# Carrying the block states one by one through keys, right side, solve and product

**Trace summary.** How to read it: one execution, slowest core, us unless ns; L and a number is a source line. 1 busy time by engine, 2 the same in 40 slices (tenths; PEclk the granted TensorE clock), 3 DMA queues, 4 the chain that set the end, 5 groups by cost and what they waited for, 6 DMA issues and landing times. The chain is left out here.

```text
span 1260.3 us, 22751 instructions; the slowest of 8 cores (1245.3 to 1260.3 us)
## 1 busy us (share of the span) xinstructions
PE 1099.1 (87%) x9189; PEld 951.8 (76%) x9189; DVE 700.3 (56%) x1538; ACT 448.0 (36%) x1013; POOL 133.3 (11%) x141
## 2 busy tenths in 40 slices
PE   5777889999779789899898899898898978599999
PEld 2445778888578579688697797796886966499998
DVE  0770183442174766758757667677676575226750
ACT  3270212333123444545435445445345354101000
POOL 0350010000212012102102102112020010000000
PEclk9758898999897899999999989999999888598999
DMA  9976861445110000000000000000000000299964
GB/s 271 296 225 186 269 198 50 140 147 167 38 34 1 18 2 17 19 1 18 18 15 3 18 18 1 18 18 18 1 18 2 1 1 2 68 316 321 325 221 154
DMA packets 48788, 115.17 MB, mean 91 GB/s; under 512 B 2925, under 2 KB 29933, under 8 KB 47662
## 3 DMA queue, kind: packets, MB, share of 16 engines
q1 hardware_dynamic: 48686, 113.72, 28.7%
HBM read 113.19 MB, written 0.52 MB: 90 GB/s over the span
## 5 line engine op out<-in xcount | busy, mean ns | idle before, releaser
L1139 PE MATMUL dn_bank<-h_hi,dn_w_lo 128*128 128x440 f32 (+1 forms) x384 | 150.0, 391 | 0.0
L1139 PE MATMUL dn_bank<-h_hi,dn_w_hi 128*128 128x440 f32 (+1 forms) x384 | 148.5, 387 | 0.0
L1139 PE MATMUL dn_bank<-h_lo,dn_w_hi 128*128 128x440 f32 (+1 forms) x384 | 144.9, 377 | 0.0
L232 PE MATMUL ps_own<-h_attention,own_w 128*128 128x130 f32 (+1 forms) x640 | 84.5, 291 | 8.4 <-DMA own_w<-in_w_dq 5.3
L232 PEld LDWEIGHTS ps_own<-h_attention,own_w 128*128 128x128 f32 x640 | 80.7, 204 | 10.0 <-issue 9.2
L232 PE MATMUL ps_late<-h,late_w 128*128 128x130 f32 x704 | 81.8, 280 | 4.0 <-DVE h L2075 4.0
L1719 DVE TENSOR_TENSOR p_masked<-dn_bank,constants 128x448 f16<-128x448 f32 x96 | 52.2, 586 | 59.2 <-PE dn_bank L1253 59.0
L232 PEld LDWEIGHTS ps_late<-h,late_w 128*128 128x128 f32 x704 | 81.6, 196 | 4.2 <-issue 4.2
L1625 DVE SCALAR_TENSOR_TENSOR v_conv<-conv_in,vectors,v_conv 128x436 f32<-128x436 f32 (+2 forms) x96 | 78.5, 817 | 1.7
L1139 PEld LDWEIGHTS dn_bank<-h_hi,dn_w_lo 128*128 128x128 f32 x384 | 74.5, 194 | 3.2
L1139 PEld LDWEIGHTS dn_bank<-h_lo,dn_w_hi 128*128 128x128 f32 x384 | 74.1, 193 | 3.4
(11 more groups left out here) (332 smaller groups left out, 2378.2 us busy)
## 6 DMA issues: line engine op xcount, KB each, us to landing
late_w<-in_w_up SPq DMA_DIRECT2D x44, 512.0 KB, 13.1
mix_w_ada<-in_w_ada SPq DMA_DIRECT2D x16, 1024.0 KB, 12.5
down_w<-in_w_down SPq DMA_DIRECT2D x8, 1408.0 KB, 11.1
ffn_w_ada<-in_w_ada SPq DMA_DIRECT2D x8, 1024.0 KB, 7.5
dn_w_raw<-in_w_dn SPq DMA_DIRECT2D x16, 512.0 KB, 3.4
x_line<-in_xT SPq DMA_DIRECT2D x8, 853.0 KB, 18.5
own_w<-in_w_aq SPq DMA_DIRECT2D x8, 512.0 KB, 7.3
own_w<-in_w_dq SPq DMA_DIRECT2D x8, 512.0 KB, 8.6
```

What stands on the lines that cost most here:

```text
L232: mm = pe.matmul(out, w[:, k, :], x(k), start=(k == 0), stop=(k == self.kt - 1))
L1139: mm = pe.matmul(out, (w_lo if v == 2 else w_hi)[tile][:, k, :], (core.h_lo if v == 1 else core.h_hi)[:, k, t0:t0 + n], start=(k == 0 and ...
```

**Old kernel.**

- median of 3 runs: 1263.6 us (1259.25 to 1265.77)
- profiled execution: 1262.1 us, span 1260.3 us
- spans of the eight cores: 1245.3 to 1260.3 us
- busy: PE, PEld, DVE, ACT, POOL: 87%, 76%, 56%, 36%, 11%
- mean granted TensorE clock: 0.927 on the slowest core
- DVE state selection, one (L1787): 0.35 us
- start to start: filler products, chain products: about 0.20 us, about 0.22 us

**Computes.**

```python
def step(s, xs):
    u_i, w_i, qg_i, qk_i, kd_i, gl_i = xs
    v_new = u_i - jnp.einsum('bhcd,bhde->bhce', w_i, s)
    o_i = jnp.einsum('bhcd,bhde->bhce', qg_i, s) + jnp.einsum('bhij,bhje->bhie', qk_i, v_new)
    s = s * gl_i[..., None, None] + jnp.einsum('bhcd,bhce->bhde', kd_i, v_new)
    return s, o_i
```

**Change tried.** The right side of a block is now made from its state (keys times state, then VectorE), solved with `ut`, copied by ScalarE and multiplied with the decayed keys; VectorE adds the decayed state. The solved pairs `xs`, the transitions `mt` and the key copy `kr` go. `CHAIN_FILL` spreads the same 72 filler products anew, and ScalarE's work on the next head's keys moves in among the blocks.

```diff
@@ -988,7 +988,7 @@
 LEVEL_SLOTS = 3 * 5
 EVAC_LEVEL = {3: 1, 5: 2}
 
-CHAIN_FILL = [8] * 4 + [3] * LAT + [7, 6, 6]
+CHAIN_FILL = [4, 4, 4, 3, 3] + [2] * (3 * LAT) + [4, 4, 4]
 NPIECE = len(PIECES)
 CONV_K = [(0, p, t) for p in range(NPIECE) for t in range(TAPS)]
 CONV_V = [(1, p, t) for p in range(NPIECE) for t in range(TAPS)]
@@ -1025,11 +1025,8 @@
-        xs = nc.alloc_sbuf_tensor_at("solved", [P, LAT, 2, P], F32, offset=core.here())
...
-        mt = nc.alloc_sbuf_tensor_at("transition_t", [P, LAT, P], F32, offset=core.here())
...
-        kr = sb("k_tok_to_state", [P, LAT, P])
...
+        carry = sb("decay_switched", [P, 2, LAT])
...
@@ -1376,9 +1373,9 @@
         def places(step):
             return [(lane, 2 * step + lane, u) for lane, u in enumerate(LANES[step])]
 
-        def block_state(u):
-
-            return bank[2 + u % 2][:, 0:P]
+        def block_bank(u, n):
+
+            return bank[2 + u % 2][:, n * P:(n + 1) * P]
 
         def intra(u):
             return {U_AF: qkd[:, 0, :], U_BF: qkd[:, 1, :], U_AB: qkd_t[:, 0, :], U_BB: qkd_t[:, 1, :]}[u]
@@ -1420,59 +1417,44 @@
                         pe.matmul(bank[2 + lane][:, 0:P], core.q_dn[:, h, q0:q0 + P], state_ready(pe, h, i), start=True, stop=True)
                         pe.matmul(bank[2 + lane][:, P:2 * P], intra(u), wv[:, lane, :], start=True, stop=True).then_inc(od, 1)
 
-            def solve_blocks(n):
-                for u in range(2 * n, min(2 * n + 2, LAT)):
-                    at = u % 2 * 2 * P
-                    pe.matmul(bank[X_BANK[n]][:, at:at + P], ut[:, u, :], vh[:, u, :], start=True, stop=True)
-                    mm = pe.matmul(bank[X_BANK[n]][:, at + P:at + 2 * P], ut[:, u, :], kr[:, u, :], start=True, stop=True)
-                mm.then_inc(xsd, 1)
-
-            def transitions(first, last, b):
-                for u in range(first, last):
-                    mm = pe.matmul(bank[b][:, (u - first) * P:(u - first + 1) * P], xs[:, u, 1, :], kd[:, u, :], start=True, stop=True)
-                mm.then_inc(mtd, 1)
             solve(0)
-            for n in range(3):
-                solve_blocks(n)
+            filler(0)
             to_state(0)
-            filler(0)
+            filler(1)
             from_state(1)
-
-            pe.wait_ge(xca, h * 2 + 1)
-            solve_blocks(3)
-            filler(1)
+            filler(2)
             solve(1)
-            pe.wait_ge(xcv, h * 2 + 1)
-            transitions(0, 4, 3)
+            filler(3)
             to_state(1)
-            filler(2)
-            pe.wait_ge(xca, h * 2 + 2)
-            pe.wait_ge(xcv, h * 2 + 2)
-            transitions(4, LAT, 7)
-            filler(3)
-            pe.wait_ge(mtc, h * 2 + 2)
+            filler(4)
             for u in range(LAT):
 
+                pe.wait_ge(sel, h * 8 + u + 1)
                 if u:
                     pe.wait_ge(accd, h * 8 + u)
-                pe.matmul(block_state(u), kd[:, u, :], xs[:, u, 0, :], start=True, stop=False)
-                pe.wait_ge(sel, h * 8 + u + 1)
-                pe.matmul(block_state(u), mt[:, u, :], s_in[:, u % 2, :], start=False, stop=True).then_inc(msd, 1)
-                filler(4 + u)
+                pe.matmul(block_bank(u, 0), chunk(kn, u), s_in[:, u % 2, :], start=True, stop=True).then_inc(bks, 1)
+                filler(5 + 3 * u)
+                pe.wait_ge(brd, h * LAT + u + 1)
+                pe.matmul(block_bank(u, 1), ut[:, u, :], r[:, u % 2, :], start=True, stop=True).then_inc(bxd, 1)
+                filler(6 + 3 * u)
+                pe.wait_ge(bwd, h * LAT + u + 1)
+                pe.matmul(block_bank(u, 2), kd[:, u, :], wv[:, u % 2, :], start=True, stop=True).then_inc(msd, 1)
+                filler(7 + 3 * u)
+            last = 5 + 3 * LAT
             from_state(2)
             if fill:
                 pe_sums(pe, h + 1)
             solve(2)
-            filler(4 + LAT)
+            filler(last)
             to_state(2)
             if fill:
                 pe_key_rows(pe, h + 1, 0)
             from_state(3)
-            filler(5 + LAT)
+            filler(last + 1)
             if fill:
                 pe_key_rows(pe, h + 1, 1)
             solve(3)
-            filler(6 + LAT)
+            filler(last + 2)
             if fill:
                 pe_key_rows(pe, h + 1, 2)
             to_state(3)
@@ -1571,28 +1553,46 @@
                     act.wait_ge(xrd, h * NLANE + i + 1)
                     act.activation(wv[:, lane, :], bank[lane][:, P:2 * P], ACT.Copy, scale=col[:, K_KAP, h, u:u + 1]).then_inc(wd, 1)
 
-            def blocks_solved(n):
-                act.wait_ge(xsd, h * 4 + n + 1)
-                act.activation(xs[:, 2 * n:2 * n + 2, :, :].rearrange("p u two n -> p (u two n)"), bank[X_BANK[n]][:, :], ACT.Copy).then_inc(xca, 1)
+            def switched(first, last):
+                for k in range(first, last):
+                    act.activation(sws[:, k, :], s0[:, 1, :], ACT.Copy, scale=split[:, S_SW + k:S_SW + k + 1]).then_inc(swd, 1)
+
+            def silu_k(p):
+                a, b = PIECES[p]
+                act.wait_ge(cvk, (h + 1) * len(CONV_K) + (p + 1) * TAPS)
+                act.activation(k_n[(h + 1) % 2][:, a:b], k_n[(h + 1) % 2][:, a:b], ACT.Silu).then_inc(silk, 1)
+
+            def square_k(p):
+                a, b = PIECES[p]
+                act.wait_ge(cvk, (h + 2) * len(CONV_K))
+                act.wait_ge(silk, (h + 1) * NPIECE + p + 1)
+                act.activation(sq[:, a:b], k_n[(h + 1) % 2][:, a:b], ACT.Square).then_inc(sqd, 1)
 
             def from_entry(step):
                 for lane, i, u in places(step):
                     act.wait_ge(od, h * 4 + i - 3)
                     act.activation(o_s[:, lane, :], bank[2 + lane][:, 0:P], ACT.Copy, scale=col[:, K_GE, h, u:u + 1]).then_inc(osd, 1)
             solved(0)
-            blocks_solved(0)
-            blocks_solved(2)
             solved(1)
 
             act.wait_ge(stt, h * NSTATE + 4)
             if h:
                 act.wait_ge(sel, h * 8)
-            for k in range(LAT + 1):
-                act.activation(sws[:, k, :], s0[:, 1, :], ACT.Copy, scale=split[:, S_SW + k:S_SW + k + 1]).then_inc(swd, 1)
+            switched(0, 2)
+            for u in range(LAT):
+                act.wait_ge(bxd, h * LAT + u + 1)
+                act.activation(wv[:, u % 2, :], block_bank(u, 1), ACT.Copy).then_inc(bwd, 1)
+                if u == 0:
+                    switched(2, 5)
+                elif u == 4:
+                    switched(5, LAT + 1)
+                if fill and u == 1:
+                    act_evacuate(act, h + 1, 3)
+                if fill and u in (1, 2, 3):
+                    silu_k(u - 1)
+                if fill and u in (3, 4, 5):
+                    square_k(u - 3)
             if fill:
-                act_evacuate(act, h + 1, 3)
-                act_silu_k(act, h + 1)
-                act_square_k(act, h + 1)
                 act_evacuate(act, h + 1, 4)
                 act_root_k(act, h + 1)
             solved(2)
@@ -1667,9 +1667,6 @@
 
             for kb, first, u0, u1 in TOK_OPS:
                 dve.wait_ge(ktd, h * 3 + kb + 1)
-                n = min(u1, LAT) - u0
-                if n > 0:
-                    dve.tensor_tensor(kr[:, u0:u0 + n, :], quad(kb, n), spread(col, u0, u0 + n, K_RSC, h), ALU.mult)
                 dve.tensor_tensor(kd[:, u0:u1, :], quad(kb, first + u1 - u0)[:, first:, :], spread(col, u0, u1, K_REST, h), ALU.mult).then_inc(kdd, 1)
             if h:
                 dve_o_scale(dve, h - 1)
@@ -1748,11 +1745,6 @@
                     for op in ops:
                         dve_conv(dve, h + 1, *op)
 
-            def blocks_solved(n):
-                a, b = 2 * n, min(2 * n + 2, LAT)
-                dve.wait_ge(xsd, h * 4 + n + 1)
-                dve.tensor_copy(xs[:, a:b, :, :].rearrange("p u two n -> p (u two n)"), bank[X_BANK[n]][:, 0:(b - a) * 2 * P]).then_inc(xcv, 1)
-
             def right_side(step):
                 for lane, i, u in places(step):
                     dve.wait_ge(ksd, h * NSTATE + i - 1)
@@ -1769,47 +1761,52 @@
                         dve.scalar_tensor_tensor(out=state_out(i), in0=state_ready(dve, h, i), scalar=col[:, K_TOT, h, u:u + 1], in1=src,
                                                  op0=ALU.mult, op1=ALU.add).then_inc(stt, 1)
 
-            def transitions(n, first, last, b):
-                dve.wait_ge(mtd, h * 2 + n + 1)
-                for u in range(first, last):
-                    ins = dve.scalar_tensor_tensor(out=mt[:, u, :], in0=mats[:, C_ID, :], scalar=col[:, K_TOT, h, u:u + 1],
-                                                   in1=bank[b][:, (u - first) * P:(u - first + 1) * P], op0=ALU.mult, op1=ALU.add)
-                ins.then_inc(mtc, 1)
-
-            def select(k):
-
-                if k:
-                    dve.wait_ge(msd, h * LAT + k)
-                else:
-                    dve.wait_ge(stt, h * NSTATE + 3)
```

(59 more changed lines are left out.)

**Predicted.** TensorE was taken to bound the stretch before, three dependent hops a block after; per head 12.0 - 6.1 - 1.2 = +4.7 us, seven heads +33, last head +13, sum +46: 1309 us, range 1286 to 1332, slower 0.93.

**Outcome.** Run time went up by 4.0%.

The kernel takes 1314.97 us (median of 4 runs, 1314.68 to 1315.10) against 1264.68 us before (median of 4): ratio 1.0405, 95% interval 1.0366 to 1.0445. It is 50.3 us slower; about 46 us had been forecast. The profiled execution has a span of 1313.2 us on its slowest core, number 7. Some executions, whatever the kernel, run a few per cent longer with a lower granted clock on the cores of one die; the ratios given here are of the others.

A forecast was written before the change was run, and what follows sets the result against it.

The forecast's parts named there:

- the chain of dependent hops: Blocks of a head with filler: each becomes three dependent hops, about 2.8 us, seven take 19.7 us in place of 7.75.
- Filler does not cover a hop: Blocks with filler: two filler products and one chain product occupy about 0.6 us of a 0.93 us hop, cannot cover it.
- The hop's price: Blocks with filler: bare hop 0.93 us at full clock, hop over ScalarE 0.95, so about 2.8 us a block.
- What the change gives back: Around the blocks with filler: about 7.3 us of 13.4 remain ahead (6.1 less); 7 fillers fewer after give back 1.2.
- The clock in heads with filler: Heads with filler: clock need not fall; it stayed at 1.00 with TensorE busy 9.13 of 13.30 us.
- The last head: Head without filler, mostly half clock: 7 x 3.7 - 8.7 = +17 us, less about 4 ahead of its chain: +13.
- The sum: Whole kernel: +4.7 us per head, +33 over seven heads, +13 in the last, +46 us in all.
- The way in which the time might have ended lower: Chain hops hide under filler as before, TensorE's 3.1 us per head counts: 1245 us; faster 0.04, the same 0.03.

**Why the prediction was right, and where it was off.**

**The main cause is the chain of dependent hops.** Each block became three round trips between TensorE and another engine. They take 0.93, 0.86 and 0.93 us, 2.72 us a block, where before one hop was hidden under three fillers and two products in 1.04 us. A head's blocks went from 7.75 to 20.2 us, 87.1 us over the seven heads with filler. When one of the three dependences was taken out, by giving the last product the right side in place of the solved and copied one, and all work was kept, a block fell to 2.09 us, the blocks of all eight heads by 25.5 us, and the kernel's ratio to the kernel before from 1.0405 to 1.0169.

**Filler does not cover a hop.** The forecast said that two fillers and a chain product, 0.6 us, cannot cover 0.93 us. They did not: weight loads filled 54% of the blocks' time after, 89% before. With three fillers to a hop the blocks took the same 20.2 us, so 21 further products were free there: filler uses the time of a hop, and does not shorten the chain.

**The hop's price.** A block was put at 2.8 us and seven at 19.7. The steady block is 2.72: the hop over VectorE took the 0.93 us read from the last head before, and the hop over ScalarE 0.86 and not 0.95, since this copy takes 0.28 us where the scaled one, from which 0.95 was put, takes 0.37. The sum was low all the same, 20.2 us: five blocks of 2.72, one of 3.62, and a last one of 2.98 that also waits for the update of `acc`. The 0.90 us more of the fifth block were not foreseen, nor the 0.26 of the last. ScalarE made three state copies behind the fifth block's copy, and VectorE waited 1.23 us for the first. Made three blocks earlier, they let that block take 2.72 us, and seven heads' blocks fell by 6.3 us.

**What the change gives back.** Ahead of the blocks 7.3 us of 13.4 were to remain; 6.83 did. After the blocks 1.2 us a head were to be saved by seven fillers fewer. At the same clock that is what came (13.88 to 12.68 us at 1.00, 15.47 to 14.28 at a mean of 0.89 and 0.88), but only 4.0 us in all in place of 8.4. In this stretch the clock falls to 1.2 GHz for a while in some heads, and did so more often: over eight cores and seven heads it stayed at 1.00 in 32 of 56 stretches before and in 14 after (mean 98.6 us where seven times 12.7 would be 88.9, before 102.6 against 97.2). Why it fell more often no run shows.

**The clock in heads with filler.** It was expected to stay at full speed in heads with filler. Among the blocks it did: 1.00 with weight loads at 54%, and 20.20 to 20.22 us in every such head of every core. Behind the blocks it fell in some heads before the change too, and in more of them after it, which makes up the 4.4 us missing from the term above.

**The last head.** Its blocks were put at 26 us at half clock and took 25.8, at a granted clock of 0.50; the hops there are about 1.24 us over VectorE and 1.16 over ScalarE. The net +13 us were too little. The blocks before had taken 8.0 us on the mean of the cores and not the 8.7 put from one core, and the time saved ahead of the blocks was 2.5 us and not 4, so +15.3 us came. Part of that second miss is the clock: before, it had stayed at 1.00 through the stretch ahead on every core, but now it fell 1.2 to 1.8 us into that stretch on six of the eight. There the stretch took 6.8 to 7.0 us, and 5.75 on the other two, where the clock fell 1.7 to 1.8 us into the blocks. With idle products in place of filler, ahead of the blocks and among them, the blocks ran at 1.00 and took 19.8 us: 6.0 of the 25.8 us are the clock, where the kernel before had lost 1.0 to it. "TensorE: Matmul & The Clock Gate" in the Trainium skill, section "What's actually happening", says that the default state is the throttled one and activity releases it; the two runs, 0.50 without and 1.00 with the products, agree.

**The sum.** Forecast +46 us, measured +50.3. Per head with filler 4.7 us were forecast and (87.1 - 46.7 - 4.0) / 7 = 5.2 came; the last head gave 2 us more than forecast. That it came so close is in part luck: per head the blocks grew 0.4 us more than forecast, the stretch ahead of them fell 0.6 us more, and the one behind them fell 0.6 us less. The way in which the time might have ended lower, that hops hide and 14 products fewer count for 3.1 us a head, did not occur: TensorE's work did fall, on a path that no longer set the time. The 1245 us put for it do not follow from its own terms either; seven times 3.1 us off 1263.6 is 1242.

**What to carry to other kernels.**

Count the dependent hops between engines before the products: here 14 products fewer a head came with 5 us more, because a block had three dependent hops in place of one that was hidden. The transition matrices were extra work that ran side by side, off the state's path. For a chain of hops read the start of one product to the start of the next, look at the share of weight loads to see whether TensorE has room, and check that operands other engines prepare are issued ahead of the step that needs them.

**What had not been foreseen.**

Neither of these stands in the forecast. More work made the last head faster: 60 further products of 440 columns kept the clock at 1.00 and its blocks fell from 25.8 to 19.8 us. And the blocks of a head took 20.2 us with 42 fillers as with 63, to within 0.02 us a head, so a stretch in which PE reads 91% busy still took 21 products more at no cost in time.
